# Moving the low part of the activations by 64 bytes within the SBUF partition

**Trace summary.** One profiled execution on the slowest core, in us unless ns is written; L12 is line 12 of the kernel. 1 busy time (PEld: TensorE's weight loads), 2 busy tenths in 40 slices (PEclk: granted clock), 3 DMA queues, 4 the chain that ended last, 5 costly groups with the idle time before them and its releaser, 6 DMA issues.

```text
span 913.4 us, 14611 instructions
## 1 busy us (share of the span) xinstructions
PE 889.0 (97%) x5672; PEld 789.0 (86%) x5672; DVE 575.2 (63%) x899; ACT 511.1 (56%) x932; POOL 90.4 (10%) x111
## 2 busy tenths in 40 slices
PE   6999999999999999999999989999999999999998
PEld 6898977888899998887878979988899789998886
DVE  5555656664676664445556998989846576665443
ACT  4466666665665554335557668787265465554330
POOL 0010000000000000001000422341152101000000
PEclk9999999999999999999999999999999999999999
DMA  9756333464455565655364544454440365655562
GB/s 339 260 184 231 118 115 114 143 228 93 143 180 185 184 208 186 204 201 192 102 206 155 186 137 142 137 165 159 99 145 1 116 206 178 188 190 185 185 190 86
DMA packets 110395, 152.22 MB, mean 167 GB/s; under 512 B 6752, under 2 KB 68344, under 8 KB 109944
## 3 DMA queue, kind: packets, MB, share of 16 engines
q1 hardware_dynamic: 110328, 151.31, 51.1%
HBM read 147.99 MB, written 3.30 MB: 166 GB/s over the span
## 4 chain that ended last, share of the span: by engine, by line
issue 48%; PE 34%; DVE 9%; ACT 4%; POOL 2%; DVEq 1%; DMA 1%; POOLq 1%; ACTq 0%; SPq 0%
PE acc L462 4%; PE acc L464 4%; PE acc L476 4%; PE acc L474 4%; PE acc L475 4%; PE acc L463 4%; DVE s_w_lo L412 3%; ACT s_w_hi L406 1%; PE acc L502 1%; PE acc L503 1%; PE acc L504 1%; DVE s_qkvT L1529 1%; DMA s_w_raw<-in_w_out 1%; ACT s_relu_i L1452 1%; POOL s_rstd L643 1%
## 5 line engine op out<-in xcount | busy, mean ns | idle before, releaser
L412 DVE TENSOR_TENSOR s_w_lo<-s_w_raw,s_w_hi 128x2048 fp32r<-128x2048 f32 (+1 forms) x198 | 312.1, 1593 | 173.7 <-ACT s_w_hi L406 173.3
L406 ACT ACTIVATE s_w_hi<-s_w_raw 128x2048 fp32r<-128x2048 f32 (+1 forms) x198 | 262.7, 1346 | 146.3 <-PE acc L464 104.2
L474 PE MATMUL acc<-s_h_hi,s_w_hi 128*128 128x256 f32 x800 | 226.2, 283 | 2.0 <-DVE s_h_lo L697 1.2
L475 PE MATMUL acc<-s_h_lo,s_w_hi 128*128 128x256 f32 x800 | 224.0, 280 | 0.0
L476 PE MATMUL acc<-s_h_hi,s_w_lo 128*128 128x256 f32 x800 | 224.0, 280 | 0.0
L474 PEld LDWEIGHTS acc<-s_h_hi,s_w_hi 128*128 128x128 f32 x800 | 150.9, 189 | 3.0 <-issue 1.5
L475 PEld LDWEIGHTS acc<-s_h_lo,s_w_hi 128*128 128x128 f32 x800 | 152.8, 191 | 0.3
L476 PEld LDWEIGHTS acc<-s_h_hi,s_w_lo 128*128 128x128 f32 x800 | 151.1, 189 | 0.0
L462 PE MATMUL acc<-s_w_hi,s_hid_hi 128*128 128x512 f32 x224 | 87.2, 389 | 0.0
L463 PE MATMUL acc<-s_w_lo,s_hid_hi 128*128 128x512 f32 x224 | 87.2, 389 | 0.0
L464 PE MATMUL acc<-s_w_hi,s_hid_lo 128*128 128x512 f32 x224 | 87.2, 389 | 0.0
(11 more groups left out here) (323 smaller groups left out, 1431.1 us busy)
## 6 DMA issues: line engine op xcount, KB each, us to landing
s_w_raw<-in_w_in SPq DMA_DIRECT2D x43, 1024.0 KB, 5.3
s_w_raw<-in_w_ff SPq DMA_DIRECT2D x32, 1024.0 KB, 5.2
s_w_raw<-in_w_mlp_up SPq DMA_DIRECT2D x16, 1024.0 KB, 5.5
s_w_raw<-in_w_mlp_down SPq DMA_DIRECT2D x16, 1024.0 KB, 5.0
s_w_raw<-in_w_out SPq DMA_DIRECT2D x8, 1024.0 KB, 5.1
s_w_raw<-in_w_mk SPq DMA_DIRECT2D x4, 1024.0 KB, 5.3
s_w_raw<-in_w_mv SPq DMA_DIRECT2D x4, 1024.0 KB, 5.0
s_w_raw<-in_w_mq SPq DMA_DIRECT2D x4, 1024.0 KB, 5.0
```

The costliest lines, as they stand in the source:

```text
L406: act.activation(w_hi[u % SPLIT_SLOTS][:, cs], w_raw[u % RAW_SLOTS][:, cs], ACT.Copy).then_inc(w_hi_done, 4 if q is None else 1)
L412: dve.tensor_tensor(w_lo[u % RAW_SLOTS][:, cs], w_raw[u % RAW_SLOTS][:, cs], w_hi[u % SPLIT_SLOTS][:, cs].bitcast(F32), ALU.subtract).then ...
L474: pe.matmul(o, wh[:, cs], hi[:, k, :], start=k == 0, stop=False)
L475: pe.matmul(o, wh[:, cs], lo[:, k, :], start=False, stop=False)
```

**Old kernel.**

- time, median of 3 runs: 912.72 us (911.35 to 916.75)
- profiled execution, its time: 915.17 us
- profiled execution, its span: 913.4 us
- TensorE matmul busy (PE): 889.0 us, 97%, 5672 instructions
- TensorE weight load busy (PEld, overlaps PE): 789.0 us, 86%
- VectorE busy (DVE): 575.2 us, 63%
- ScalarE busy (ACT): 511.1 us, 56%
- TensorE's granted clock: 0.998

**Computes.**

```python
# first block
h = rmsnorm(x, g_mix_pre);  proj = h @ w_in
...
x = x + rmsnorm(y @ w_out, g_mix_post)
h = rmsnorm(x, g_mem_pre);  mem_n = rmsnorm(mem, g_mem_kv)
y = memory_cross_attention(h, mem_n, w_mq, w_mk, w_mv, w_mo)
...
h = rmsnorm(x, g_ff_pre);   y = square(relu(h @ w_ff1)) @ w_ff2
# second block
h = rms_norm(x, norm_mix_g);  proj = h @ w_in
...
x = x + merged @ w_out
x = x + square(relu(rms_norm(x, norm_mlp_g) @ w_mlp_up)) @ w_mlp_down
```

**Patch.** A block of 16 floats (64 bytes in each partition) that stood behind `h_lo` now stands between `h_hi` and `h_lo`. `h_hi` stays at 64 bytes modulo 256; `h_lo` goes from 64 to 128 modulo 256. All tiles behind the pair keep their addresses, and no instruction is added, removed or moved.

```diff
         sb("before_h", [P, 112])
         h_hi = sb("h_hi", [P, KC, S], F32R)
+        sb("between_h", [P, 16])
         h_lo = sb("h_lo", [P, KC, S], F32R)
-        sb("behind_h", [P, 16])
         x = sb("x", [P, NT, D])
```

**Estimate beforehand.** TensorE was taken to bound the kernel. Possible gains of 3.2 us (low part moving) and 1.7 us (stationary), 4.9 us together, were credited at a third, about 1.5 us, giving 911.5 us, between 904 and 920.

**After the run.** New time over old: 1.0059, so slower.

| | before | after |
|---|---|---|
| time, median of 7 runs | 912.62 us (910.62 to 916.75) | 917.66 us (917.22 to 918.20) |
| ratio after to before | | 1.0059, 95% interval 1.0037 to 1.0081 |
| span of the profiled execution | 913.4 us | 916.4 us |
| TensorE matmul busy (PE) | 889.0 us | 892.4 us |
| VectorE, ScalarE busy | 575.2 us, 511.1 us | 575.2 us, 511.5 us |

The kernel became slower, by 5.0 us at the medians. It also became steadier: the runs after lie within 1.0 us of each other, those before within 6.1 us, and the slowest before come near the runs after. The profiled execution of before was a long one (915.17 us), so the two traces differ by only 3.0 us.

A forecast was written before the change was run, and what follows sets the result against it.

The forecast's parts named there:

- TensorE bounds the kernel, so a nanosecond there goes straight into the end.: Whole span: TensorE's matmuls are busy for 889.0 of 913.4 us, with no idle time before those reading h's low part.
- Only the 800 + 336 matmuls that read the low part are touched, 356.3 us.: 800 matmuls with the low part moving, 224.0 us, and 336 with it stationary, 132.3 us; nothing else moves.
- Median 281 ns and fastest 276 ns: the new address might bring all to the fastest, 3.2 us.: The 800 matmuls with the low part moving: all at the fastest, 4 ns of mean each, would gain 3.2 us.
- Form A, in which pieces of h are stationary, gains up to 1.7 us.: The 336 matmuls with the low part stationary: reaching the hidden layer's 389 ns from 393, 397 and 393 gains 1.7 us.
- The strongest way to slower: moving reads collide with the weight loads that overlap them, 13 ns on each of 800 matmuls, 923 us.: Low part moving, at the new offset: 10.4 us lost on 912.7; slower by over 1% had a chance of 0.15.

**Why the prediction was right in size and wrong in direction.**

The main cause of the measured slowdown: the change moves the low part of h from 64 to 128 modulo 256, while the high part stays at 64 and the weights at 128, and this takes away the short pace of the products in which h moves and weights are stationary. A group of three matmuls then takes some 353 ns or more in every stretch on h, where the kernel before took 340 to 342 ns in some stretches (about 300 of 800 groups in its profiled execution) and 353 ns in the rest. With the low part 256 bytes further, at 64 modulo 256 again, the short pace and the time were back: 911.88 us, ratio 1.0000 to the kernel before. With the low part at 192 the short pace was as absent as after the change, at 917.73 us against 917.66. So it is not only that the new place is the weights' own offset (128); with the offsets swapped it was the same, 918.07 us. The place relative to the weights matters: with both parts at the weights' offset nearly all groups took 359 to 360 ns, and with h at the same addresses and the weights 64 bytes further the 340 ns were back in whole stretches. Whether the two parts have to lie alike, or each of them 64 bytes below the weights, is not settled: with both parts 64 bytes above the weights 16 groups ran at 340 ns, which the second reading doesn't allow, and the rest at 353.

The prediction said 911.5 us, a gain of about 1 us, between 904 and 920, within 1% most likely; it measured 917.66 us, 0.6% slower. Point by point:

- *TensorE bounds the kernel, so a nanosecond there goes straight into the end.* Right on the whole: the trace's span grew by 3.0 us and TensorE's busy time by 3.4 us. But not every nanosecond arrived. The lost pace was worth 300 x 13 ns = 3.9 us in these two traces, with 0.9 us from form A, and four waits of TensorE for other engines became shorter by 1.8 us.
- *Only the 800 + 336 matmuls that read the low part are touched, 356.3 us.* This was wrong twice. Busy times of matmuls are no shares of the span: each lasts 280 ns while the next starts after 113 to 118 ns. And the matmuls on the high part slowed too: in the first MLP after the change the three matmuls of a group start 117, 120 and 116 ns before the next one on average, against 113 to 114 each at the short pace. What changes is the pace of the whole group, 13 ns for three, so that the low part's place set the speed of all 2,400 matmuls on h.
- *Median 281 ns and fastest 276 ns: the new address might bring all to the fastest, 3.2 us.* This is the step that failed, and it turned the direction. The 276 ns were read as what a better address might reach, and the distance to 281 as spread from waits and traffic; so the sum held a gain of 1.5 us and no loss, where 5.0 us were lost. They are two paces of the kernel before: one stretch had 276/276/281 ns (min/median/max), another 281/281/282. 276 ns was what the old address already gave in part of the stretches, and the change took it away (after: 280/282/284 in the first of the two). Looking at this line stretch by stretch in the trace before, instead of over the span, would have shown the two paces.
- *Form A, in which pieces of h are stationary, gains up to 1.7 us.* It lost a little. Its busy time on the low part is 132.3 us before and after, and from start to start its matmuls on h went from 229.3 to 230.2 ns, about 0.9 us in all. The low part at the hidden layer's offset did not get the hidden layer's 389 ns; its means stayed at 391 to 399 ns.
- *The strongest way to slower: moving reads collide with the weight loads that overlap them, 13 ns on each of 800 matmuls, 923 us.* The right kind of cause, as far as the offsets tell, with nearly the right price by luck: the 13 ns were the distance of two means on the memory tokens, 289 and 276 ns, but the median is 276 ns in both and a few long matmuls, up to 385 ns, raise the first. What the runs showed is 13 ns per group of three, 800 groups, 10.4 us if all had run at the short pace. At the medians 5.0 us was lost, because the kernel before runs many of its stretches at the long pace anyway. How many seems to change from run to run, which is inferred from two traces: the first MLP ran at the long pace in the trace of before and at the short one in that of the kernel with the low part 256 bytes further, and the runs of before lie between 908.59 and 917.74 us, those after the change between 917.22 and 918.20 us.

That it is a matter of the moving operand against the weights, both read by TensorE, is inferred from the offsets. The trace has no record of a collision, and the tiles of the weights are also written by ScalarE and VectorE. Against those writers speaks that the pace holds without a break. This is the busy time of each engine while the kernel before ran 207 groups at 281/281/282 ns in the first MLP (window, then PE, PEld, DVE, ACT, POOL busy us with counts, granted clock, DMA share, GB/s):

```profile
268.00:341.00 73.00, 73.00 (x622) 73.00 (x621) 47.44 (x41) 40.90 (x48) 3.34 (x6) 1.00 0.61 195
```

VectorE is idle for 25.6 of the 73 us and ScalarE for 32.1. Of the groups, 59 lie wholly in VectorE's idle time and 81 wholly in ScalarE's, and all of them take 352 to 355 ns, like the rest. Both engines are idle together for only 2.7 us, in which no whole group lies, so this doesn't exclude the two taken together, and what the DMA writes is not separated. The granted clock is 1.00 there, and also in the same stretch at the short pace (the low part 256 bytes further). The Trainium skill says, in TensorE: Matmul & The Clock Gate, section "Step-by-step: what each phase is for", that TensorE has two independent SBUF read ports and that loading the next tile's weights doesn't steal read bandwidth from the running matmul. No run here separates the two ports. What the runs show is that the two operands' places are not independent in time: with the same instructions and h at the same addresses, weights 64 bytes further changed the groups on h from 360 ns to 340 or 353.

Three things stay open: what picks the short or the long pace where both are possible (the same stretch had either in two executions), which access it is that waits, and which of the two readings of the offsets is right.

**What to carry to other kernels.**

Where one operand streams through TensorE while the other is loaded, treat the offset of one relative to the other as a tuning parameter of its own. In this kernel steps of 64 bytes were worth 13 to 20 ns per three matmuls of 256 columns, and a shift by 256 bytes nothing. An edit that shifts tiles by 64 bytes can change it, and that may look like a gain or loss of the edit itself. Judge matmuls by start to start within one stretch, not by busy time or a mean over the span, and look for two paces before reading a minimum as a margin.

**What the runs showed of the hardware that was not expected.**

- A kernel with one program and fixed addresses has two stable paces, 340 and 353 ns per group, each kept over hundreds of matmuls at a granted clock of 1.00. The spread of its runs (908.59 to 917.74 us) fits this: of the five kernels with at most one unit at the short pace, each had its runs within 1.6 us. The granted clock doesn't order the runs of before: those at 1.00 go from 908.59 to 915.44 us.
- The best relation is not the same for both forms. With h moving and weights stationary, an equal offset was the worst (359 to 360 ns per group) and 64 bytes below the weights the best. With the hidden layer stationary and weights moving, the equal offset was the better of two: 389 ns and 226.7 ns from start to start, against 388 to 394 and 229.0 ns with the weights moved by 64 bytes. With h stationary it was the best of three: 228.2 ns on average at the weights' offset, 229.3 at 64 bytes below and 233.3 at 64 above.
- With the moving operand 128 bytes from the weights (the memory tokens, once the weights were moved), groups took 355 to 360 ns. Of the four relations that were run with both parts alike, only 64 bytes below the weights gave the short pace in many whole stretches; 64 bytes above gave it in one unit of 16 groups.
